# Moving three modulation products from the softmax attention to between the gate/up units of the next feed-forward

## The chip, the cores and the metric

One core of one Trainium2 chip runs the whole program. The metric is the device time of one execution in microseconds (us), the median of several runs. TensorE multiplies matrices (PE in the profile, PEld its weight loads), VectorE (DVE), ScalarE (ACT) and GpSimd (POOL) work on elements, SyncE (SP) issues the weight transfers from memory.

## What is computed

Two transformer-like stacks run on 256 tokens of width 1024. Before each sub-layer of the first stack, `adaln` turns the conditioning vector c into a shift, a scale and a gate of 1024 values each:

```
def adaln(c, w, b):
    m = jax.nn.silu(c.astype(jnp.float32)) @ w + b
    shift, scale, gate = jnp.split(m, 3, axis=-1)
    return shift[:, None, :], scale[:, None, :], gate[:, None, :]
...
            sh, sc, g = adaln(c, e_mod_mix_w[j], e_mod_mix_b[j])
            h = rmsnorm(x, e_norm_mix[j]) * (1.0 + sc) + sh
            y = even_mixer(h, e_w_in[j], e_fox_fb[j], e_gla_w2[j], e_gla_b2[j], e_gla_norm[j], e_w_o[j])
            x = x + (g * y).astype(x.dtype)
            sh, sc, g = adaln(c, e_mod_ffn_w[j], e_mod_ffn_b[j])
            h = rmsnorm(x, e_norm_ffn[j]) * (1.0 + sc) + sh
            y = swiglu(h, e_ffn_gate[j], e_ffn_up[j], e_ffn_down[j])
            x = x + (g * y).astype(x.dtype)
...
            sh, sc, g = adaln(c, o_mod_mix_w[j], o_mod_mix_b[j])
            h = rmsnorm(x, o_norm_mix[j]) * (1.0 + sc) + sh
```

There are four such `adaln` (even mixer, even feed-forward, odd mixer, odd feed-forward). The even mixer holds a softmax attention with 8 heads ("FOX") beside a linear attention; the odd mixer is a state-space model (S5).

## The kernel before

**Modulations.** The four `adaln` products are cut into 24 units, numbered 0 to 23, six for each `adaln` (two for the shift, two for the scale, two for the gate). One unit is 512 columns of the weight: two loads of 1 MB into one set of the ring, eight instructions of VectorE that multiply the eight blocks of rows by silu(c) and add them up (`products_in_place`, one instruction on L3168 and seven on L3171, called rows below), four column sums on TensorE (`mod_in_attention` on L1367, or `modulation` and `mod_sums` on L1343), and the bias (`mod_out`). Units 10 and 11 are the gate of the even feed-forward, 12 and 13 the shift of the odd mixer, 14 and 15 its scale, 16 and 17 its gate.

**The ring.** All weights go through a ring of three sets of two slots. Every stage takes whole units of the ring in one fixed order over the whole program (`STAGE_UNITS`, `Unit`). SP issues the loads of unit c after TensorE is done with unit c - 3 (`freed`), in the program's order, so a load that has to wait holds back everything behind it on SP.

**The stretch at hand**, in order: the input products of the even mixer with units 4 to 9; the linear attention; the softmax attention with units 10 to 14; the output product (two units, L1267) with unit 15; the even feed-forward; S5.

**The softmax attention** (`attention(FOX, ...)`) is a pipeline over 11 steps. In step s TensorE does the scores of head s (L1551, L1553), turns the probabilities of head s - 2 (L1566), and multiplies those of head s - 3 with the values (L1581, L1582). VectorE takes the maxima of head s (L3401), then divides head s - 1 by its sum (L3410, L3413). In steps 0 and 1 VectorE also ends the linear attention (`gla_end`, L3506 to L3512). Between the steps the modulations are spread by hand: unit 10's eight rows before step 0, then from step 2 on five rows a step (`OM_ROWS`, 32 rows for units 11 to 14), and the sums of the five units on TensorE after steps 3, 5, 7, 8 and 10 (`OM_SUMS`).

**The gate/up units.** The even feed-forward has eleven gate/up units (gate 0 to gate 10) and four down units. Weights and inputs are split in a rounded high part and the rest. For gate i, ScalarE makes the high part of each slot (L2449), VectorE the low part (`even_low`, L3287), TensorE does 12 passes of 8 products (L1395, L1399, L1403), ScalarE the silu (L2576), VectorE the product of gate and up (L3281). VectorE's order in `step(i)` is: low part of slot 0 of gate i + 1, product of gate i, low part of slot 1 of gate i + 1.

**S5's weights.** GpSimd works on them beside the gate/up units (`s5_weights`): after gate 0 it clears an area (L995), then builds the powers of the first half of the input matrix (`b_powers(0)`, L1069 to L1077), then a table of angles (L1091 to L1098), then `b_powers(1)`. TensorE transposes the results (`b_turned`, L1673) after gates 4, 5, 6 and 7 (first half, two chunks of the sixteen each) and after gate 10 (second half):

```
    BT_AFTER = {4: (0, 1), 5: (2, 3), 6: (4, 5), 7: (6, 7), 10: (8, 9, 10, 11)}
...
            def b_turned(c):
                m, n = divmod(c, 2)
                h, first = divmod(4 * m, 16)
                pe.wait_ge(bw_ready, h + 1)
```

The raw matrix comes in two halves, whose transfers (`b_half_in`, L835) stand on SP's queue right behind the loads of gate 3 and of gate 8, and `b_powers` waits for them (`raw_in`):

```
                        for s, name in enumerate(("e_ffn_gate", "e_ffn_up")):
                            load(u, s, w3(name, 0)[:, :, i * COLS:(i + 1) * COLS])
                        if i in (3, 8):
                            b_half_in((3, 8).index(i))
```

Of the kernel before, what the change touches and what calls it, by code (L numbers as in the profile page):

```python
# [10 lines left out]
ALU = mybir.AluOpType  # L11
# [6 lines left out]
KD = D // P  # L18
# [3 lines left out]
GU_UNITS = FF // COLS  # L22
# [5 lines left out]


STAGE_UNITS = dict(  # L30
    mod_em=4, even_in=13, mod_om=5, s5_prep=0, even_out=3, even_ffn=15 + 4, s5_tab=0, s5_in=2, s5_glu=4, s5_out=4,
    moe=15 * E_EXP, final=0, ffn1_0=15, ssd_in=17, ssd_out=4, ffn2_0=16, ple_0=2, ffn1_1=15, na_in=6, na_out=2,
    ffn2_1=16, ple_1=2)
ORDER = list(STAGE_UNITS)
# [35 lines left out]
def program(nc, A, out, stages=ORDER):  # L70
    base, n_units = {}, 0
# [52 lines left out]
    vc = sb("vc", [P, 5, P])  # L124
# [6 lines left out]
    bank_sum, bank_x = banks[7], banks[6]  # L131
# [587 lines left out]

    IN_MODS, OM_MODS, OUT_MOD = 4, 10, 15
    EF_UNITS = [("gate", n) for n in range(GU_UNITS)]
    EF_UNITS += [("mod", 16), ("down", 0), ("mod", 17), ("down", 1), ("mod", 18), ("down", 2), ("mod", 19), ("down", 3)]
    S5_UNITS = [("s5_glu", 0, "glu", 0), ("s5_glu", 1, "mod", 20), ("s5_glu", 2, "glu", 1), ("s5_glu", 3, "mod", 21),
                ("s5_out", 0, "out", 0), ("s5_out", 1, "mod", 22), ("s5_out", 2, "out", 1), ("s5_out", 3, "mod", 23)]


    OM_SUMS = (3, 5, 7, 8, 10)
    OM_ROWS = [(n, k) for n in range(1, 5) for k in range(KD)]  # L730
    mod_count = lambda n: KD * n
    mods_flat = mods[:, :, :].rearrange("p m c -> p (m c)")

    def gate_unit(n):
        return Unit(base["even_ffn"] + EF_UNITS.index(("gate", n)))
    even_high = lambda s: high_area(64 + KD * s, KD)
# [18 lines left out]
    with nc.Block() as block:  # L755
# [476 lines left out]
        def _(pe):  # L1232
# [309 lines left out]
            def attention(at, banks_ready):  # L1542
# [43 lines left out]
                for step in range(at.heads + 3):  # L1586
# [6 lines left out]
                    if at is FOX and step in OM_SUMS:  # L1593
                        mod_om(OM_SUMS.index(step))

# [1531 lines left out]
        def _(ve):  # L3127
# [57 lines left out]
            def mod_gain(m, last):  # L3185

                name = ("e_norm_mix", "e_norm_ffn", "o_norm_mix", "o_norm_ffn")[m]
                if last is not None:
                    ve.wait_ge(evac, last + 1)
                nc.vector.scalar_tensor_tensor(out=gains[:, m, :], in0=mods[:, m, KD:2 * KD], scalar=1.0,  # L3190
                                               in1=vcol(name, 0, KD), op0=ALU.add, op1=ALU.mult).then_inc(mod_ready, 1)
# [24 lines left out]
            def even_ffn():  # L3216
                first = base["even_ffn"]
                shift = NORMS["ef"][2]

                def step(u, i):  # L3220
                    if i + 1 < GU_UNITS:
                        even_low(i + 1, 0)
                    ve.wait_ge(gate_steps, silus[0] + i + 1)
                    gate_times_up(u, i)
                    if i + 1 < GU_UNITS:
                        even_low(i + 1, 1)

                norm("ef")
                for k in range(KD):
                    ve.wait_ge(h_high, k + 1)  # L3230
                    nc.vector.scalar_tensor_tensor(out=h_lo[:, k, :], in0=hT[:, k, :], scalar=shift(k), in1=as_f(h_hi[:, k, :]),
                                                   op0=ALU.add, op1=ALU.subtract).then_inc(h_low, 1)
                for at, (kind, i) in enumerate(EF_UNITS):
                    u = Unit(first + at)

                    if kind == "down" and at + 1 < len(EF_UNITS):
                        products_in_place(Unit(first + at + 1), mod_count(EF_UNITS[at + 1][1]))
                    if kind == "down" and i == 0:
                        c_widened()
                    if kind == "mod" and i == 18:  # L3240
                        c_times_powers()
                    if kind == "gate":
                        step(u, i)
                        if i == GU_UNITS - 2:
                            products_in_place(Unit(first + at + 2), mod_count(EF_UNITS[at + 2][1]))
                    if kind == "mod":
                        mod_out(u, i, banks[2 * u.r])
                    if kind == "down":
                        ve.wait_ge(unit_done, u.at(1))
                        add_to_x(u, i, lambda k: mods[:, 1, 16 + k:17 + k])  # L3250
                        if i == 0:
                            mod_gain(2, base["even_out"] + 2)
                silus[0] += GU_UNITS

            def add_to_x(u, i, gate):
# [138 lines left out]
            def attention(at, meanwhile=None):  # L3394
                def maxima(h):
                    g = at.first + h
                    ve.wait_ge(score_ready, g + 1)
                    if h >= PROBS:
                        ve.wait_ge(prob_tr, g - PROBS + 1)
                    for a in range(2):  # L3400
                        tally.up(nc.vector.tensor_tensor_reduce(  # L3401
                            out=like(probs[:, h % PROBS, at.span(a)], at.mask(h, a)), in0=like(banks[h % 2][:, at.span(a)], at.mask(h, a)),
                            in1=at.mask(h, a), scale=1.0,
                            scalar=-3e38, op0=ALU.add, op1=ALU.max, accum_out=row_max[:, h % 2, a:a + 1]))
                    tally.wait(ve)
                    nc.vector.tensor_scalar(row_max[:, h % 2, :], row_max[:, h % 2, :], -1.0, None, ALU.mult).then_inc(score_max, 1)

                def divide(h):
                    ve.wait_ge(prob_exp, at.first + h + 1)
                    tally.up(nc.vector.reciprocal(row_inv[:, h % 2, :], row_sum[:, h % 2, :]))  # L3410
                    tally.wait(ve)
                    for a in range(2):
                        ins = nc.vector.tensor_scalar(probs[:, h % PROBS, at.span(a)], probs[:, h % PROBS, at.span(a)],  # L3413
                                                      row_inv[:, h % 2, a:a + 1], None, ALU.mult)
                    ins.then_inc(prob_ready, 1)

                for step in range(at.heads + 1):
                    if step < at.heads:
                        maxima(step)
                    if step >= 1:  # L3420
                        divide(step - 1)
                    if at is FOX and step < 2:
                        meanwhile(step)
                    if at is FOX and step >= 2:
                        for n, k in OM_ROWS[5 * (step - 2):5 * (step - 1)]:
                            mod_om(n, (k,))

            def even_mixer():
# [59 lines left out]
                at = 4 * IN_MODS  # L3488
# [12 lines left out]
                def gla_end(j):  # L3501
# [13 lines left out]
                attention(FOX, gla_end)  # L3515
                ve.wait_ge(unit_done, base["mod_om"] + STAGE_UNITS["mod_om"])
                at = 4 * OM_MODS
                nc.vector.tensor_tensor(mods_flat[:, at:at + 20], bank_sum[:, 0:20], vc[:, 2, at:at + 20], ALU.add)\
                    .then_inc(evac, STAGE_UNITS["mod_om"])

            def s5_prep():
# [681 lines left out]
```

## Time and profile before

| | before |
|---|---|
| median of 3 runs | 2948.47 us (2945.54 to 2949.32) |
| profiled execution | 2949.95 us, span 2948.2 us |
| TensorE busy | 2819.5 us, 96% of the span |
| VectorE busy | 1947.4 us, 66% |
| ScalarE busy | 1403.0 us, 48% |
| GpSimd busy | 279.4 us, 9% |
| mean granted TensorE clock | 0.970 |

The profiled execution is one of its own; all times of a view count from the start of its span. A view's row of the time line gives the start of a group of equal instructions, the time it took, the engine, the line of the code, what it writes and reads, how many there were, and in brackets the idle time ahead of it with what ended it. TensorE runs at one of two levels; PEclk is the mean granted share of the upper one, 2.4 GHz.

### The profile page before, as it was taken

Reading aid. Unit: us, or ns where it says so; the run is one execution under the profiler, and the core shown is the slowest. Engines: PE = TensorE matmul, PEld = TensorE weight load, DVE = VectorE, ACT = ScalarE, POOL = GpSimd, SP = SyncE. Lnnn points to the kernel's source line nnn. Section 1 sums busy time; section 2 is a strip of 40 time slices with the busy share of each in tenths; the row PEclk is TensorE's granted clock in tenths of the full one; section 3 lists DMA queues with packets and bytes.
Section 4 is the critical chain, followed back from the end, with each engine's and each line's share of the span. In section 5 each row is a group of like instructions: output and inputs, shape, how many; then the busy total and the mean of one; then the engine's idle time right before and its main releaser. Section 6 shows DMA issues by size and latency. Waiting matters only on the chain.

```text
span 2948.2 us, 39664 instructions
## 1 busy us (share of the span) xinstructions
PE 2819.5 (96%) x15582; PEld 2447.0 (83%) x15583; DVE 1947.4 (66%) x2308; ACT 1403.0 (48%) x1568; POOL 279.4 (9%) x248
## 2 busy tenths in 40 slices
PE   6988999998999999999998999999999999998999
PEld 5768988887888888888877888888888988896888
DVE  5475453546898889887454773785477577485775
ACT  2222431316777777776343552343555455335554
POOL 1003861400000000000001000012100010010000
PEclk8969999998999999999999999999999999999999
DMA  8845664365999999998453563433356456472553
GB/s 265 275 143 156 185 214 135 99 228 202 337 361 351 340 342 362 350 341 305 171 198 102 176 210 119 142 115 115 117 192 212 139 172 209 154 184 81 177 187 111
DMA packets 504828, 609.70 MB, mean 207 GB/s; under 512 B 50201, under 2 KB 371836, under 8 KB 504700
## 3 DMA queue, kind: packets, MB, share of 16 engines
q1 hardware_dynamic: 502224, 606.82, 61.6%
q8 instruction: 94, 1.54, 0.2%
q10 hardware_dynamic: 2476, 1.06, 0.1%
q14 instruction: 34, 0.28, 0.0%
HBM read 605.75 MB, written 1.05 MB: 206 GB/s over the span
## 4 chain that ended last, share of the span: by engine, by line
PE 81%; DVE 7%; DMA 4%; issue 3%; ACT 3%; POOL 2%; SPq 0%; DVEq 0%; ACTq 0%; POOLq 0%
PE bank L1450 13%; PE bank L2038 7%; PE bank L1454 7%; PE bank L1442 7%; PE bank L1884 4%; PE bank L1888 4%; PE bank L1897 4%; PE bank L1267 3%; PE bank L1319 3%; PE bank L1797 3%; PE bank L1946 2%; PE bank L1937 2%; DMA ring<-in_o_exp_down 2%; PE bank L1938 2%; PE bank L1802 1%
## 5 line engine op out<-in xcount | busy, mean ns | idle before, releaser
L3287 DVE TENSOR_TENSOR ring_r<-ring,store_area_r 128x2048 fp32r<-128x2048 f32 (+1 forms) x344 | 809.1, 2380 | 216.5 <-ACT store_area_r L2449 213.6
L2449 ACT ACTIVATE store_area_r<-ring 128x2048 fp32r<-128x2048 f32 (+1 forms) x344 | 670.5, 1974 | 222.7 <-PE bank L1454 57.2
L1450 PE MATMUL bank<-hT_sq_r,store_area_r 128*128 128x512 f32 x1376 | 348.5, 395 | 0.6 <-DVE ring_r L3287 0.6
L1450 PEld LDWEIGHTS bank<-hT_sq_r,store_area_r 128*128 128x128 f32 x1376 | 250.0, 191 | 46.0 <-DVE ring_r L3287 0.9
L2038 PE MATMUL bank<-hT,ring 128*128 128x256 f32 x1024 | 229.9, 380 | 0.0
L3743 DVE TENSOR_TENSOR ring_r<-ring,store_area_r 128x3072 fp32r<-128x3072 f32 x64 | 195.0, 3088 | 49.2 <-ACT store_area_r L2882 49.2
L2038 PEld LDWEIGHTS bank<-hT,ring 128*128 128x128 f32 x1024 | 190.8, 190 | 27.1 <-issue 3.1
L1454 PEld LDWEIGHTS bank<-hT_sq_r,ring_r 128*128 128x128 f32 x1376 | 187.9, 191 | 13.5
L2882 ACT ACTIVATE store_area_r<-ring 128x3072 fp32r<-128x3072 f32 x64 | 163.5, 2561 | 74.5 <-DMA ring<-in_o_exp_down 57.4
L1454 PE MATMUL bank<-hT_sq_r,ring_r 128*128 128x256 f32 x1376 | 191.9, 282 | 0.0
L1193 POOL TENSOR_TENSOR silu_g<-silu_g 128x768 f32<-128x768 f32 (+2 forms) x14 | 29.9, 2134 | 1706.8 <-ACT silu_g L2461 1336.3
L1884 PE MATMUL bank<-store_area_r 128*128 128x512 f32 x624 | 160.4, 399 | 4.1 <-issue 4.1
L1888 PE MATMUL bank<-store_area_r 128*128 128x512 f32 x624 | 155.3, 391 | 0.0
L1897 PE MATMUL bank<-ring_r,store_area_r 128*128 128x512 f32 x616 | 152.5, 390 | 0.0
L1888 PEld LDWEIGHTS bank<-store_area_r 128*128 128x128 f32 x624 | 118.0, 189 | 25.2
L1884 PEld LDWEIGHTS bank<-store_area_r 128*128 128x128 f32 x624 | 115.1, 190 | 28.0 <-issue 4.3
L1897 PEld LDWEIGHTS bank<-ring_r,store_area_r 128*128 128x128 f32 x616 | 115.2, 188 | 23.7
L1450 PE MATMUL bank<-act_both_r,store_area_r 128*128 128x512 f32 x528 | 126.2, 391 | 3.2 <-DVE act_both_r L3331 3.2
L1937 PE MATMUL bank<-store_area_r,act_r 128*128 128x512 f32 x308 | 122.7, 398 | 0.5 <-DVE act_r L3750 0.5
L1938 PE MATMUL bank<-store_area_r,act_r 128*128 128x512 f32 x308 | 120.2, 390 | 0.0
L1450 PEld LDWEIGHTS bank<-act_both_r,store_area_r 128*128 128x128 f32 x528 | 97.0, 188 | 23.5 <-DVE act_both_r L3331 4.9
L3171 DVE SCALAR_TENSOR_TENSOR ring<-ring,csil 128x512 f32<-128x512 f32 x140 | 112.7, 805 | 4.8
(560 smaller groups left out, 4811.3 us busy)
## 6 DMA issues: line engine op xcount, KB each, us to landing
ring<-in_o_exp_gate SPq DMA_DIRECT2D x88, 1024.0 KB, 7.1
ring<-in_o_exp_up SPq DMA_DIRECT2D x88, 1024.0 KB, 7.2
ring<-in_ffn_w_gu SPq DMA_DIRECT2D x88, 1024.0 KB, 6.7
ring<-in_o_exp_down SPq DMA_DIRECT2D x32, 1536.0 KB, 8.5
ring<-in_ffn_w_down SPq DMA_DIRECT2D x32, 1408.0 KB, 8.7
ring<-in_o_exp_down SPq DMA_DIRECT2D x32, 1280.0 KB, 11.3
ring<-in_ssd_w_in SPq DMA_DIRECT2D x32, 1024.0 KB, 6.9
ring<-in_e_mod_mix_w SPq DMA_DIRECT2D x12, 1024.0 KB, 9.1
```

The lines of the kernel that those rows point to most:

```text
L1442: i = mm(out, w(k), x(k), start=(p == k == 0), stop=(p == 2 and k == blocks - 1))
L1450: mm(bank[:, :], w_hi(k), x_both(k), start=(start and k == blocks[0]), stop=False)
L1454: i = mm(bank[:, half * T:(half + 1) * T], w_lo(k), x_hi(k), start=False, stop=(stop and k == blocks[-1]))
L1884: mm(out, xg_r[:, k, HIGH], moe_cols(i, k, high_place(u)), start=(k == 0), stop=False)
L1888: mm(out, xg_r[:, k, LOW], moe_cols(i, k, high_place(u)), start=False, stop=False)
L1897: ins = mm(moe_out(banks[2 * u.r], i), xg_r[:, k, HIGH], moe_low(u, i, k), start=False, stop=(k == KD - 1))
L1937: mm(out, act_r[:, k, HIGH], high[:, j, :], start=(k == 0), stop=False)
L1938: mm(out, act_r[:, k, LOW], high[:, j, :], start=False, stop=False)
L2038: ins = mm(dense_bank(i, s)[:, half * T:(half + 1) * T], slot(u, s, KD)[:, k, half * P:(half + 1) * P], h(k), start=(k == 0), stop=(k == K ...
L2449: activation(dst, slot(u, s, kk), ACT.Copy).then_inc(w_high, 1)
L3287: nc.vector.tensor_tensor(slot(u, s, kk, rounded=True), slot(u, s, kk), as_f(high), ALU.subtract).then_inc(w_low, 1)
L3743: vec.tensor_tensor(down_wide(u, rounded=True)[:, j:j + m, :], down_wide(u)[:, j:j + m, :], as_f(down_high_wide(i)[:, j:j + m, :]), ALU.su ...
```

## The change

Units 13, 14 and 15 leave the attention and the output product. The attention keeps units 10 and 11 (sums after steps 3 and 8, two rows a step for unit 11), the output product takes unit 12 in place of 15, and units 13, 14 and 15 follow gates 1, 4 and 7, each with its own unit of the ring. VectorE does the eight rows of such a unit right after `step` of the gate before (after gate 0, 3 and 6). The attention has three units of the ring fewer and the feed-forward three more, so that all later units keep their places.

```
-    mod_em=4, even_in=13, mod_om=5, s5_prep=0, even_out=3, even_ffn=15 + 4, s5_tab=0, s5_in=2, s5_glu=4, s5_out=4,
+    mod_em=4, even_in=13, mod_om=2, s5_prep=0, even_out=3, even_ffn=15 + 7, s5_tab=0, s5_in=2, s5_glu=4, s5_out=4,
...
-    IN_MODS, OM_MODS, OUT_MOD = 4, 10, 15
-    EF_UNITS = [("gate", n) for n in range(GU_UNITS)]
+    IN_MODS, OM_MODS, OUT_MOD = 4, 10, 12
+    EF_UNITS = []
+    for n in range(GU_UNITS):
+        EF_UNITS += [("gate", n)] + ([("mod", 13 + n // 3)] if n in (1, 4, 7) else [])
     EF_UNITS += [("mod", 16), ("down", 0), ("mod", 17), ("down", 1), ("mod", 18), ("down", 2), ("mod", 19), ("down", 3)]
...
-    OM_SUMS = (3, 5, 7, 8, 10)
-    OM_ROWS = [(n, k) for n in range(1, 5) for k in range(KD)]
+    OM_SUMS = (3, 8)
+    OM_ROWS = [(1, k) for k in range(KD)]
...
                     if kind == "gate":
                         step(u, i)
-                        if i == GU_UNITS - 2:
+                        if EF_UNITS[at + 1][0] == "gate" and EF_UNITS[at + 2][0] == "mod":
                             products_in_place(Unit(first + at + 2), mod_count(EF_UNITS[at + 2][1]))
...
                         if i == 0:
-                            mod_gain(2, base["even_out"] + 2)
+                            mod_gain(2, first + EF_UNITS.index(("mod", 15)))
...
                     if at is FOX and step >= 2:
-                        for n, k in OM_ROWS[5 * (step - 2):5 * (step - 1)]:
+                        for n, k in OM_ROWS[2 * (step - 2):2 * (step - 1)]:
                             mod_om(n, (k,))
...
-                nc.vector.tensor_tensor(mods_flat[:, at:at + 20], bank_sum[:, 0:20], vc[:, 2, at:at + 20], ALU.add)\
+                nc.vector.tensor_tensor(mods_flat[:, at:at + 8], bank_sum[:, 0:8], vc[:, 2, at:at + 8], ALU.add)\
                     .then_inc(evac, STAGE_UNITS["mod_om"])
```

## Rows read from the trace of the kernel before

**Rows 1.** The page, part 4: engines on the chain that ended last.
```profile
PE 81%; DVE 7%; DMA 4%; issue 3%; ACT 3%; POOL 2%; SPq 0%; DVEq 0%; ACTq 0%; POOLq 0%
```

**Rows 2.** Windows: attention in two parts, gates 1 to 4; busy us, clock, DMA.
```profile
168.20:193.60 25.40, 20.92 (x66) 12.49 (x65) 22.49 (x54) 8.19 (x26) 0.00 (x0) 0.67 0.18 59
193.60:208.50 14.90, 12.09 (x62) 8.08 (x61) 14.21 (x40) 4.16 (x17) 0.00 (x0) 0.96 0.65 207
...
278.60:324.50 45.90, 45.90 (x384) 45.83 (x382) 22.50 (x12) 17.24 (x12) 36.61 (x33) 1.00 0.64 190
```

**Rows 3.** Time line of SP's queue around the loads of gates 3 and 4.
```profile
278.59 0.37 SPq L764 DMA_DIRECT2D ring<-in_e_ffn_gate  x1
...
279.63 1.31 SPq L835 DMA_DIRECT2D std<-in_o_b_re  x1
280.98 6.63 SPq L835 DMA_DIRECT2D std<-in_o_b_im  x1
290.11 0.37 SPq L764 DMA_DIRECT2D ring<-in_e_ffn_gate  x1
```

**Rows 4.** Time line of GpSimd: first and last instructions of `b_powers(0)` and of `b_powers(1)`.
```profile
290.30 0.62 POOL L1069 TENSOR_TENSOR store_area<-std,store_area 128x256 f32<-128x256 f32 x1 [8.17 <-DMA std<-in_o_b_im]
...
319.38 5.08 POOL L1077 TENSOR_TENSOR store_area<-store_area 64x256 f32<-64x256 f32 x4
...
363.01 0.62 POOL L1069 TENSOR_TENSOR store_area<-std,store_area 128x256 f32<-128x256 f32 x1 [7.58 <-PE bank L1673]
...
392.92 4.50 POOL L1077 TENSOR_TENSOR store_area<-store_area 64x256 f32<-64x256 f32 x4
```

**Rows 5.** Time line of TensorE: transposes after gates 4 and 10, sums of unit 16.
```profile
324.51 1.09 PE L1673 MATMUL bank<-ident,store_area 128*128 128x128 f32 x8
...
397.48 1.09 PE L1673 MATMUL bank<-ident,store_area 128*128 128x128 f32 x8 [0.16 <-POOL store_area L1077]
...
399.87 0.95 PE L1343 MATMUL bank<-ones,ring 128*128 128x1 f32 x8
```

**Rows 6.** Time line of VectorE, rows of two successive attention steps.
```profile
193.31 3.90 DVE L3171 SCALAR_TENSOR_TENSOR ring<-ring,csil 128x512 f32<-128x512 f32 x5
...
198.53 0.75 DVE L3171 SCALAR_TENSOR_TENSOR ring<-ring,csil 128x512 f32<-128x512 f32 x1
```

**Rows 7.** Time line of TensorE: attention steps, then the output product.
```profile
187.77 0.79 PE L1551 MATMUL bank<-store_area 64*128 64x128 f32 x2
...
193.62 0.60 PE L1551 MATMUL bank<-store_area 64*128 64x128 f32 x2
...
196.95 1.05 PE L1367 MATMUL bank<-ones,ring 128*128 128x1 f32 x8
197.93 0.48 PE L1551 MATMUL bank<-store_area 64*128 64x128 f32 x2
...
199.92 0.49 PE L1566 MATMUL bank<-ident,store_area 128*128 128x128 f32 x3
...
201.14 0.48 PE L1551 MATMUL bank<-store_area 64*128 64x128 f32 x2
...
218.22 15.52 PE L1267 MATMUL bank<-act,ring 128*128 128x256 f32 x64 [0.39 <-issue]
...
234.15 14.08 PE L1267 MATMUL bank<-act,ring 128*128 128x256 f32 x64
```

**Rows 8.** Time line of VectorE: a low part after gate 0, rows of unit 16.
```profile
281.02 2.29 DVE L3287 TENSOR_TENSOR ring_r<-ring,store_area_r 128x2048 fp32r<-128x2048 f32 x1 [1.11 <-ACT store_area_r L2449]
...
391.37 7.40 DVE L3171 SCALAR_TENSOR_TENSOR ring<-ring,csil 128x512 f32<-128x512 f32 x7
```

**Rows 9.** DMA issues of 276 to 292 us: median us to landing is last.
```profile
ring<-in_e_ffn_gate SPq DMA_DIRECT2D x2, 1024.0 KB, 5.3
```

**Rows 10.** Time line of TensorE: restart after an idle time ahead of the feed-forward.
```profile
252.79 1.84 PE L1343 MATMUL bank<-ones,ring 128*128 128x1 f32 x8 [4.56 <-DVE ring L3171]
254.49 5.79 PE L1329 MATMUL bank<-sq,ones 128*128 128x256 f32 x16
```

## The prediction, on record before the changed kernel ran

> **What bounds the kernel now.** I read the page's chain first: four fifths of the span lie on TensorE [rows 1], so a change pays where TensorE idles, or runs at its lower level, on the chain. Then windows by stage. In the attention VectorE is busy 22.49 of 25.40 us and 14.21 of 14.90 [rows 2]: it sets the pace, and TensorE waits for it between the heads. In gates 1 to 4 it is the other way round: TensorE busy 45.90 of 45.90 at the full clock, VectorE 22.50, the transfers at 0.64 of their time [rows 2]. By these windows the change takes work from an engine that is full to the same engine where it is half idle. Then the time lines of the other engines in the gate stage, because there the moved units also take places in the ring and on SP's queue. The reader is to see three things: a gate takes 290.11 - 278.59 = 11.52 us [rows 3]; GpSimd starts `b_powers(0)` when its transfer has landed, at 290.30, and ends at 319.38 + 5.08 = 324.46 [rows 4]; TensorE's first transposes of that result start at 324.51 [rows 5]. GpSimd's half is ready 0.05 us before TensorE wants it: no slack at all, though TensorE shows no wait there.
>
> **What the attention gives.** 24 of its 32 spread rows go (and unit 15's eight in the output product become unit 12's). Five rows take 3.90 us, 0.78 each; the rest of VectorE's step, from 197.21 to 198.53, 1.3 [rows 6]. So its step falls from 5.2 us to 1.3, or 2.9 with two rows, and TensorE becomes the limit: a step of it at the full clock without sums is 201.14 - 197.93 = 3.21 us, of which the scores are 1.99 and the rest 1.22 [rows 7].
>
> Up to 193.62, the start of step 5, TensorE was already the limit (its step there, from 187.77, took 5.85 at the lower level of 1.2 GHz) [rows 7], so I change nothing before it. From there: step 5 without sums 3.33 (193.62 to 196.95) [rows 7], steps 6 and 7 twice 3.21, to 203.37. Step 8: 1.22, the sums of unit 11 at 0.98 (196.95 to 197.93), and an estimated 0.5 of waiting for the division of head 6, to 206.1. Steps 9 and 10 without scores: 1.22 and two thirds of it, 0.8, to 208.1; the copy of the last heads 0.5, an estimate too. The output product starts at 208.6 in place of 218.22: -9.6. In it TensorE should find itself at the full level already: its first unit took 15.52 where the second took 14.08 [rows 7], another -1.4. **Attention: -11.0**, with bounds of -12 and -8 (each of the last steps 0.8 longer).
>
> The loads allow it. The first output unit's is now issued before the attention and the second's after unit 10's sums, at 187.8. What follows (load of gate 0, its parts, unit 12's rows, the norm) hangs on the end of the first output unit as before and comes 11 us earlier as a whole.
>
> **What the gate stage costs in place.** Three units of eight rows, four sums and one addition each.
>
> - VectorE: after gate 0 it ends its low part at 283.3 [rows 8]; eight rows at 0.78 end at 289.6, before gate 1 ends at 290.11, and the next low part 2.3 us later, when TensorE has done unit 13's sums (0.95 [rows 5]) and the first pass of gate 2 (0.96, a twelfth of 11.52). Nothing is lost, with a slack of 0.1 to 0.3; if it is late, TensorE waits that much, three times.
> - TensorE: sums 0.95 each, of which 0.1 overlap: 0.9. Unit 13's come before the transposes and vanish in the wait below; units 14 and 15 cost 1.8, less the 0.16 that TensorE waited for GpSimd after gate 10 [rows 5]: **+1.6**.
> - Loads: 6 MB more in the stage, 0.64 busy; a gate's load now follows the end of the gate two before it, 11.5 us ahead, mostly. Slot 0 is wanted half a gate later (5.8 us), when ScalarE has time for it, and a slot landed in 5.3 [rows 9]. On SP, gate 4's load stands behind the two issues of the raw half, which hold the queue until 280.98 + 6.63 = 287.6, 9 us after the gate [rows 3]; it is wanted 17 to 18 after it. Taken at nothing; without that cover TensorE would wait as long as a load is late.
>
> **What the moved place in the ring costs.** Gate 3 was the fourth unit of its stage, so its load waited for gate 0. With unit 13 ahead of it, it is the fifth and waits for gate 1. Behind it on SP stands the raw first half for `b_powers(0)` [rows 3]: it is issued a whole gate later, 11.52 us. GpSimd waits for nothing else there (8.17 us of idle time ended by this transfer [rows 4]), so `b_powers(0)` starts at end of gate 0 + 11.52 + 11.71 and takes 34.16 us, ending 57.4 us after gate 0. TensorE wants it 45.9 after gate 0 (324.51 - 278.59), or 46.8 with unit 13's sums. It idles 10.6 us, and the stage is behind by the whole **+11.5**.
>
> Is GpSimd's 34.16 the same? During it VectorE will do one low part fewer and the eight rows of unit 14 more. `b_powers(1)` ran beside just such a set, unit 16's rows, and took 363.01 to 397.42, 34.4 [rows 4]; VectorE's seven rows took 7.40 then in place of 5.5 [rows 8]. So +0.3 at most, and unit 14's rows end while TensorE waits anyway. The Trainium skill, SBUF — State Buffer, section "Who interferes with whom", says that a VectorE instruction with two inputs in SBUF and a GpSimd one that reads SBUF exclude each other for the whole instruction. The trace agrees that both get longer, but they take turns.
>
> After an idle time the clock is at its lower level. Ahead of the feed-forward, after 4.56 us of idling, the sums took 1.84 (0.95 at the full level) and 16 products 5.79 (16 x 0.22 = 3.5 at the full level) [rows 5, 7, 10]: 3.2 us lost. In the gate stage work is denser; I take **+2.5**, bounds 0 and 4.
>
> Later in the stage the delay isn't paid twice. The second half (behind gate 8, now freed by gate 6) is issued at the end of gate 6 and lands some 11.7 later; TensorE's transposes after gate 7, for which `b_powers(1)` waits too, come 13.3 later (0.9 + 11.52 + 0.9). Slack 1.6; the table of angles ends before. Then 34.4 of GpSimd stand against three gates and unit 15's sums, 35.4.
>
> **Sum.** -11.0 + 1.6 + 11.5 + 2.5 = +4.6 us. The profiled execution took 2949.95 (span 2948.2), 1.5 above the median of 2948.47; on the median it gives 2953.1, and I say 2953. What a measurement of this kernel can tell from no change is about 0.2%, 5.9 us: the attention's gain is real, and the feed-forward gives it back.
>
> **Rivals.**
>
> 1. *The late transfer is hidden.* If `b_powers(0)` ended in time, because it runs faster or the transposes wait for less than I read, the sum would be -11.0 + 2.7 = -8.3: 2940, faster. For it: no wait shows in the trace of before at 324.51. Against it: 0.05 us of slack and an 11.5 us later start. It decides from the point where GpSimd's half takes under 24 us.
> 2. *VectorE's rows shut GpSimd out.* If unit 14's eight rows (6.2 us) ran back to back and GpSimd stood still, `b_powers(0)` would end about 4 us later than I say (6.2 less the 2.1 of the low part that falls away): +8.7, 2957. For it: both engines' instructions get longer beside each other [rows 4, 8]. Against it: the 34.4 beside unit 16's rows. The rule of the Trainium skill's SBUF — State Buffer named above, taken to its end, gives this case.
> 3. *The attention does not get shorter.* If TensorE stayed at the lower level from 193.62 on, each step would take 5.85 in place of 3.21 and the output product would start later than now, by about 4 us: with the stage's +15.6, 2967 or more. For it: TensorE holds less work per step. Against it: in the window from 193.60, clock 0.96, TensorE was busy 12.09 of 14.90 [rows 2], and it will be busier.
>
> **Chances.** My forecast 0.76 (its own range 2949.5 to 2957.5; about a third of it lies above 2954.4, where slower begins); the rivals 0.08, 0.10 and 0.06. Faster 0.08, same 0.53 (0.52 + 0.01), slower 0.39 (0.24 + 0.09 + 0.06). The range leaves out rival 1 and rival 3 and reaches to the end of the second and to a stall shorter by 4 and an attention better by 1: 2945 to 2960.
>
> **What would show it.** Right: the output product starts 9 to 10 us earlier; TensorE idles some 10 us ahead of the transposes after gate 4, released by GpSimd's L1077; GpSimd's first L1069 starts 23 us after the end of gate 0 instead of 11.7; the products after that run at half speed for some microseconds; no wait of TensorE for VectorE's low parts; 0.9 us between gates 7 and 8. Wrong: no idle time there, a start of the output product after 212, or a wait for GpSimd also after gate 10.

## The result, and the profile after

The changed kernel took 2954.42 us (median of 15 runs, 2950.2 to 2959.4), the kernel before 2948.47 beside it (15 runs): a ratio of 1.0023, with an interval of 1.0016 to 1.003. It is slower by 5.95 us, 0.2%, and the interval does not include 1. The size is just that of the 0.2% (5.9 us) which the prediction took for the least that a measurement of this kernel can tell. The profiled execution took 2955.49 us with a span of 2953.7, 5.5 above that of before. TensorE is busy 2816.7 us, VectorE 1949.2, GpSimd 271.7; the mean granted clock is 0.971.

The page's chain of the changed kernel answers to [rows 1] and is much the same, so the answer must come from the stages:

```profile
PE 81%; DVE 7%; DMA 4%; ACT 3%; issue 3%; POOL 2%; SPq 0%; DVEq 0%; ACTq 0%; POOLq 0%
```

Windows of the changed kernel, with the columns of [rows 2] (length; busy us of TensorE, its weight loads, VectorE, ScalarE, GpSimd; granted clock; DMA share; GB/s): the attention in two parts, then unit 13's sums with gates 2 to 4, the wait, gate 5 with the transposes and sums ahead of it, gate 6.

```profile
165.10:190.50 25.40, 20.93 (x67) 12.49 (x66) 19.73 (x50) 8.54 (x27) 0.00 (x0) 0.64 0.19 61
190.50:205.40 14.90, 14.24 (x59) 8.85 (x58) 7.29 (x31) 5.21 (x19) 0.00 (x0) 0.81 0.12 38
278.60:313.90 35.30, 35.30 (x297) 35.30 (x296) 21.61 (x16) 12.95 (x9) 22.55 (x23) 1.00 0.85 246
313.90:325.50 11.60, 0.34 (x3) 0.13 (x2) 8.09 (x6) 2.40 (x2) 11.30 (x10) 0.72 0.57 181
325.50:342.10 16.60, 16.55 (x112) 16.55 (x113) 2.45 (x2) 3.11 (x3) 15.79 (x12) 0.78 0.40 128
342.10:355.40 13.30, 13.30 (x115) 13.30 (x114) 5.58 (x4) 5.93 (x7) 7.71 (x6) 1.00 0.48 159
```

VectorE no longer fills the second part of the attention (7.29 of 14.90 in place of 14.21), and TensorE does (14.24 in place of 12.09). But 11.60 us have come in which TensorE does next to nothing while GpSimd is busy 11.30, and the gate behind them runs at a clock of 0.78.

How much of the attention's time was waiting for VectorE? TensorE's time line of the kernel before, behind the steps of [rows 7], has the longest wait of that part and two of the sums that left it:

```profile
208.53 0.90 PE L1566 MATMUL bank<-ident,store_area 128*128 128x128 f32 x3 [2.45 <-DVE store_area L3413]
...
210.84 1.87 PE L1367 MATMUL bank<-ones,ring 128*128 128x1 f32 x8
...
215.96 1.87 PE L1367 MATMUL bank<-ones,ring 128*128 128x1 f32 x8
```

From 187.77 to 203.3 TensorE had no gap; behind that it waited some 3 us for VectorE in all, and 2.45 is the most of it. The rest of what the attention gives is mostly TensorE's own: sums that it no longer does there, and the lower clock level behind that wait (the sums take 1.87 us in place of 1.05). The prediction read from VectorE's busy share that it sets the pace. That is true of the end of the attention, and of two waits near its start (2.94 and 1.54 us) that the changed kernel has as well.

TensorE's time line of the changed kernel, against [rows 5], [rows 7] and [rows 10]: the first attention scores and steps, the output product, the restart, the stage's transposes.

```profile
165.06 0.49 PE L1553 MATMUL bank<-store_area 64*128 64x128 f32 x2
...
190.48 0.79 PE L1553 MATMUL bank<-store_area 64*128 64x128 f32 x2
...
196.31 0.48 PE L1553 MATMUL bank<-store_area 64*128 64x128 f32 x2
...
199.52 0.48 PE L1553 MATMUL bank<-store_area 64*128 64x128 f32 x2
...
208.16 14.08 PE L1269 MATMUL bank<-act,ring 128*128 128x256 f32 x64 [0.47 <-ACT act L2631]
...
241.62 1.84 PE L1345 MATMUL bank<-ones,ring 128*128 128x1 f32 x8 [4.89 <-DVE ring L3173]
...
325.56 1.97 PE L1675 MATMUL bank<-ident,store_area 128*128 128x128 f32 x8 [11.32 <-POOL store_area L1079]
327.31 1.71 PE L1345 MATMUL bank<-ones,ring 128*128 128x1 f32 x8
328.88 2.05 PE L1397 MATMUL bank<-hT_sq_r,store_area_r 128*128 128x256 f32 x8
...
342.17 1.03 PE L1675 MATMUL bank<-ident,store_area 128*128 128x128 f32 x8
...
403.28 1.03 PE L1675 MATMUL bank<-ident,store_area 128*128 128x128 f32 x8
```

SP's queue, against [rows 3] (267.31 is the end of gate 0, 278.83 that of gate 1):

```profile
267.31 0.37 SPq L766 DMA_DIRECT2D ring<-in_e_ffn_gate  x1
...
278.83 0.37 SPq L766 DMA_DIRECT2D ring<-in_e_ffn_gate  x1
...
279.86 1.53 SPq L837 DMA_DIRECT2D std<-in_o_b_re  x1
281.43 5.55 SPq L837 DMA_DIRECT2D std<-in_o_b_im  x1
```

GpSimd, against [rows 4]: first and last instructions of both halves.

```profile
290.59 0.62 POOL L1071 TENSOR_TENSOR store_area<-std,store_area 128x256 f32<-128x256 f32 x1 [19.73 <-DMA std<-in_o_b_im]
...
322.62 2.88 POOL L1079 TENSOR_TENSOR store_area<-store_area 64x256 f32<-64x256 f32 x4
...
368.22 0.62 POOL L1071 TENSOR_TENSOR store_area<-std,store_area 128x256 f32<-128x256 f32 x1 [18.08 <-PE bank L1675]
...
397.34 4.24 POOL L1079 TENSOR_TENSOR store_area<-store_area 64x256 f32<-64x256 f32 x4
```

VectorE, against [rows 6] and [rows 8]: rows of an attention step; rows of unit 13 and the low part behind them; rows of unit 14.

```profile
195.74 1.53 DVE L3173 SCALAR_TENSOR_TENSOR ring<-ring,csil 128x512 f32<-128x512 f32 x2
...
272.47 5.47 DVE L3173 SCALAR_TENSOR_TENSOR ring<-ring,csil 128x512 f32<-128x512 f32 x7
277.86 2.28 DVE L3289 TENSOR_TENSOR ring_r<-ring,store_area_r 128x2048 fp32r<-128x2048 f32 x1
...
308.61 7.63 DVE L3173 SCALAR_TENSOR_TENSOR ring<-ring,csil 128x512 f32<-128x512 f32 x7
```

And the loads of gates 1 to 3 and their neighbours, against [rows 9]:

```profile
ring<-in_e_ffn_gate SPq DMA_DIRECT2D x3, 1024.0 KB, 5.4
```

The reader is to see one chain. The first raw transfer for GpSimd is issued behind gate 1's end in place of gate 0's (279.86, 12.55 after 267.31; before 1.04 after). GpSimd's first product starts 23.28 us after gate 0 (before 11.71), its half ends at 325.50, and TensorE's transposes start at 325.56 after 11.32 us of idling. The first eight then take 1.97 instead of 1.09, and it is 16.61 us to the next transposes, which a gate with its sums does in 13.3 at the full level (13.34 in e8, below). VectorE's two rows a step take 1.53 us in place of five for 3.90, TensorE shows no wait for unit 13's rows or for the low part behind them, a gate's load lands in 5.4 us as before, and the restart ahead of the feed-forward (4.89 of idle time, then 1.84) is that of [rows 10].

**A finer ruler than the medians.** The start of the attention scatters by 4 us between executions, whatever the kernel. Two distances leave it out: from the first attention scores (165.06) to the end of gate 0 (267.31), and from there to the transposes after gate 10 (403.28). The first still differs by up to 4.4 us between two traces of one kernel, the second by 0.4 at most. The second is set against 119.06, the mean of the two traces of the kernel before. b2 and a2 are second traces of the kernel before and of the changed one (2949.78 and 2955.11 us, one run each).

> The kernel before unchanged, for a second trace: how much the start of the attention (168.2 us), the stretch from there to the first transposes of the second half (229.3 us) and the rest (2550.7 us) differ from one execution to the next. Theory: up to some 3 us each, so that a profiled span alone can't tell 5 us. Rival: under 0.5 us each, then the later parts of the other kernels' traces differ because of their edits.

> The changed kernel again, for a second trace. Theory: TensorE idles 10.5 to 12 us ahead of the transposes after gate 4 again, GpSimd's first product 23.3 us after gate 0; the attention up to the output product 43.1 us, or 40.5 where the clock rises one step earlier.

Between the two traces of the kernel before, the start of the attention differs by 3.3 us, the stretch from there to the transposes after gate 10 by 4.7 and the rest by 1.5, so one profiled span alone can't tell 5 us. a2 came as expected: 11.05 us of idling, GpSimd's first product 23.14 us after gate 0, 40.30 us from the scores to the output product.

e1 to e10 are the experiments below.

| kernel | scores to gate 0's end | gate 0's end to transposes after gate 10 | second, against before |
|---|---|---|---|
| before, b2 | 110.4, 114.8 | 118.9, 119.2 | |
| after, a2 | 102.3, 99.5 | 136.0, 135.8 | +16.8 |
| e2 | 110.5 | 129.7 | +10.6 |
| e1, e9 | 102.5, 102.3 | 125.0, 124.9 | +5.9 |
| e6, e10 | 102.5, 100.2 | 121.2, 121.2 | +2.1 |
| e3 | 99.9 | 128.2 | +9.1 |
| e4 | 102.5 | 128.0 | +8.9 |
| e5 | 99.5 | 141.9 | +22.8 |
| e8 | 102.2 | 132.8 | +13.7 |
| e7 | 101.1 | 120.4 | +1.3 |

In the first column the three traces with the attention of before (before, b2, e2) have a mean of 111.9, the ten with the changed one (all others but e7) 101.3, which is 10.6 less. With +16.8 that makes +6.2; measured were +5.95. So close a fit is partly chance, since each mean mixes traces in which the clock rose at different steps (see below).

### The profile page after: what moved, and what is told of

The parts are those of the page before. It is cut to its first block, busy times and chain, and to the rows that moved or that the text cites. A ratio compares the mean times of both kernels' runs of the same rounds, so it can differ in the third digit from the quotient of the medians.

```text
span 2953.7 us, 39670 instructions
## 1 busy us (share of the span) xinstructions
PE 2816.7 (95%) x15582; PEld 2445.1 (83%) x15583; DVE 1949.2 (66%) x2311; ACT 1403.5 (48%) x1568; POOL 271.7 (9%) x248
## 3 DMA queue, kind: packets, MB, share of 16 engines
q8 instruction: 94, 1.54, 0.2%
HBM read 605.75 MB, written 1.05 MB: 205 GB/s over the span
## 4 chain that ended last, share of the span: by engine, by line
PE 81%; DVE 7%; DMA 4%; ACT 3%; issue 3%; POOL 2%; SPq 0%; DVEq 0%; ACTq 0%; POOLq 0%
PE bank L1452 13%; PE bank L2040 7%; PE bank L1456 7%; PE bank L1444 7%; PE bank L1886 4%; PE bank L1890 4%; PE bank L1899 4%; PE bank L1269 3%; PE bank L1321 3%; PE bank L1799 3%; PE bank L1948 2%; DMA ring<-in_o_exp_down 2%; PE bank L1939 2%; PE bank L1940 2%; PE bank L1804 1%
## 6 DMA issues: line engine op xcount, KB each, us to landing
ring<-in_o_exp_down SPq DMA_DIRECT2D x32, 1280.0 KB, 11.5
```

## The experiments

**e1 and e9: the raw half in its old place in time.** The first raw half is issued behind gate 2's load instead of gate 3's, so it waits for gate 0 again; nothing else differs from the changed kernel.

```diff
-                        if i in (3, 8):
-                            b_half_in((3, 8).index(i))
+                        if i in (2, 8):
+                            b_half_in((2, 8).index(i))
```

> The changed kernel with one edit: the raw first half of the input matrix stands on SP's queue behind gate 2's load instead of gate 3's. Gate 2 now waits for gate 0, as gate 3 did in the kernel before, so the half is issued at the same distance from gate 0 as before. My theory (the late transfer starves GpSimd, and TensorE waits for GpSimd after gate 4): GpSimd's first product 11.7 us after gate 0 instead of 23.3, the 11.3 us of idle time ahead of the transposes shrinks to 0 to 1.5 us (unit 14's rows still meet the end of the first half), no fall of the clock; 2948.5 - 11.5 + 2.5 + 0.5 = 2940, range 2938 to 2943. Rival (TensorE loses the time to VectorE's rows between the gates, wherever the half is issued): idle time stays at 8 us or more, 2952 to 2955. Rival (the attention's gain is an effect of the profiled run alone): 2948 to 2951.

Measured: 2940.54 us against 2948.61, ratio 0.9974 (0.9965 to 0.9984). One number in a tuple takes 14 us from the changed kernel and makes it faster than before. TensorE's time line of e1:

```profile
315.93 1.09 PE L1675 MATMUL bank<-ident,store_area 128*128 128x128 f32 x8 [0.16 <-POOL store_area L1079]
...
318.02 1.02 PE L1345 MATMUL bank<-ones,ring 128*128 128x1 f32 x8 [1.00 <-DVE ring L3173]
...
320.55 1.88 PE L1401 MATMUL bank<-hT_sq_r,ring_r 128*128 128x256 f32 x8 [0.45 <-DVE ring_r L3289]
322.23 1.91 PE L1405 MATMUL bank<-hT_sq_r,store_area_r 128*128 128x256 f32 x8
...
332.69 1.04 PE L1675 MATMUL bank<-ident,store_area 128*128 128x128 f32 x8
```

The wait for GpSimd is 0.16 us. Now another shows that the long one had covered: unit 14's sums wait 1.00 us for VectorE's rows, the next passes 0.45 for the low part queued behind these, and then eight products take 1.9 us instead of 1.12. To the next transposes it is 16.76 us, no less than in the changed kernel. The time is in its range, but a fall of the clock was not expected. VectorE's time line of e1 has those rows:

```profile
309.82 8.05 DVE L3173 SCALAR_TENSOR_TENSOR ring<-ring,csil 128x512 f32<-128x512 f32 x7
```

And GpSimd's has its half beside them:

```profile
280.32 1.85 POOL L1071 TENSOR_TENSOR store_area<-std,store_area 128x256 f32<-128x256 f32 x1 [7.93 <-DMA std<-in_o_b_im]
...
311.38 4.50 POOL L1079 TENSOR_TENSOR store_area<-store_area 64x256 f32<-64x256 f32 x4
```

Seven rows take 8.05 us beside GpSimd's half, which takes 35.6 itself; unit 13's, while GpSimd is idle, took 5.47. The same kernel was run again as e9, beside e8 and e10:

> The kernel with the half behind gate 2 again, on the same chip as the next one, and a second trace of it. Theory: unit 14's rows beside GpSimd make TensorE wait 1 us and now and then lower the clock; 2940.5 again, range 2938.5 to 2942.5, and gate 5 between 11.5 and 13.8 us.

Measured: 2942.88 us against 2949.08, 0.9977 (0.9967 to 0.9986), 0.4 above the range; the same two waits, 0.99 and 0.45, and 16.76 us once more.

**e2: the delay alone.** The kernel before, with its raw half behind gate 4's load, so that it waits for gate 1; all modulations stay where they were.

```diff
-                        if i in (3, 8):
-                            b_half_in((3, 8).index(i))
+                        if i in (4, 8):
+                            b_half_in((4, 8).index(i))
```

> The kernel before with one edit: the raw first half stands behind gate 4's load instead of gate 3's, so it is issued 11.5 us later; no modulation is moved. My theory: the whole loss of the changed kernel's feed-forward but for the sums, that is 11.5 us of idle time less nothing, and some 3 us at the lower clock level after it: 2948.5 + 14.5 = 2963, range 2959 to 2965. Rival (the wait needs VectorE's moved rows beside GpSimd): under 4 us, 2948 to 2953.

Measured: 2959.63 us against 2948.61, 1.0041 (1.0027 to 1.0055): +11.0. TensorE and GpSimd of e2:

```profile
332.33 1.97 PE L1673 MATMUL bank<-ident,store_area 128*128 128x128 f32 x8 [9.15 <-POOL store_area L1077]
```
```profile
300.17 0.62 POOL L1069 TENSOR_TENSOR store_area<-std,store_area 128x256 f32<-128x256 f32 x1 [19.49 <-DMA std<-in_o_b_im]
...
329.39 2.88 POOL L1077 TENSOR_TENSOR store_area<-store_area 64x256 f32<-64x256 f32 x4
```

The wait comes without any unit between the gates. It is 9.15 us because GpSimd's half took only 32.1 here. I had taken its length for a constant; it depends on what VectorE does beside it. Six low parts fell into the half of the kernel before (34.2), five into this one, and five with unit 14's rows into that of the changed kernel (34.9). It lost less to the clock, too: to the next transposes it is 13.99 us, 1.5 over the 12.45 of before, where the changed kernel lost 3.3 (e8, below).

**e3 and e4: two other ways around the wait.** e3 leaves the transfer late and asks for its result a gate later; e4 puts units 13 to 15 after gates 4, 6 and 8, so that gate 3's load is the fourth of the stage again.

```diff
-    BT_AFTER = {4: (0, 1), 5: (2, 3), 6: (4, 5), 7: (6, 7), 10: (8, 9, 10, 11)}
+    BT_AFTER = {5: (0, 1, 2, 3), 6: (4, 5), 7: (6, 7), 10: (8, 9, 10, 11)}
```


> The changed kernel with one edit: the first four chunks are transposed after gate 5 (before: two after gate 4, two after gate 5), so TensorE has gate 5 to do while GpSimd ends; the half is as late as in the changed kernel. My theory: GpSimd ends 58.2 us after gate 0, gate 5 some 59.3 after it: idle time under 1 us, some 0.7 us for copies between four chunks in a row, no fall of the clock: 2940, range 2937 to 2943. Rival (GpSimd isn't what TensorE lacks): 2952 to 2957.


```diff
-        EF_UNITS += [("gate", n)] + ([("mod", 13 + n // 3)] if n in (1, 4, 7) else [])
+        EF_UNITS += [("gate", n)] + ([("mod", 11 + n // 2)] if n in (4, 6, 8) else [])
```


> The changed kernel with units 13, 14 and 15 after gates 4, 6 and 8 instead of 1, 4 and 7: gate 3 keeps its place in the ring, so the half behind it is issued at the old distance from gate 0. Three units of rows and sums are still in the gate stage. My theory: no long wait after gate 4; unit 13's rows meet the end of the first half and unit 15's the second half on GpSimd, about 1 us of idle time each: 2948.5 - 11.5 + 2.7 + 2 = 2942, range 2939 to 2945. Rival (rows between the gates cost TensorE the time): 2951 to 2956. Rival (VectorE's rows shut GpSimd out for their whole time): 6 us each, two long waits, 2949 to 2953.

Measured: e3 2945.88 us, ratio 0.9996 (0.9986 to 1.0005); e4 2944.03, 0.9985 (0.9976 to 0.9994). e4 came in its range; e3 is 3 us above its own and can't be told from the kernel before. Both lose the long wait, both keep small ones. In e3 the sums waited 1.81 us for unit 14's rows, and the doubled transposes 2.19 for ScalarE's copy of the ones before. In e4 each of the three units stands where GpSimd or the low parts keep VectorE, and each makes TensorE wait (1.00, 0.96 and 1.25 us). TensorE's time line of e4 (the first of the three) is worth setting beside e1's:

```profile
315.05 1.02 PE L1345 MATMUL bank<-ones,ring 128*128 128x1 f32 x8 [1.00 <-DVE ring L3173]
...
317.57 1.21 PE L1401 MATMUL bank<-hT_sq_r,ring_r 128*128 128x256 f32 x8 [0.45 <-DVE ring_r L3289]
```

The two waits are e1's to the hundredth; the products behind them keep their speed.

**e5 and e8: what the clock costs.** In the wait of the changed kernel TensorE multiplies ones, with no use for the result: 48 products in e5, 24 in e8. The delay stays, the idling goes.

```diff
+                        if i == 4:
+                            for _ in range(48):
+                                mm(bank_x[:, 0:T], ones[:, 0:P], ones[:, :], start=True, stop=True)
```

> The changed kernel with 48 extra products of TensorE (128x256, ones by ones, some 0.22 us each, 10.6 us in all, result unused) between gate 4 and the transposes that wait for GpSimd. They fill the idle time of 11.3 us with work that nobody needs, so the wait stays and only the fall of the clock should go. My theory (the wait costs 11.5 us and the lower clock level after it about 3 more): transposes, sums and gate 5 after the wait take 13.3 us instead of 16.6; 2954.4 - 3 = 2951.5, range 2949.5 to 2953.5. Rival (the clock after the wait costs nothing): unchanged or slower by what the filler overshoots, 2954 to 2956.

Measured: 2959.71 us against 2949.38, 1.0039 (1.0026 to 1.0053). That is outside the range. The filler was mis-sized: 48 products took 20.88 us, 9.6 more than the wait, so the time says nothing. Hence e8, with `range(24)`:

> The filler again at its right size: with 48 products it lasted 20.9 us (0.435 us each, since one product of 256 columns leaves two records of 0.22) and overshot the wait by some 9 us. Now 24 products, 10.4 us, in the idle time of 11.3. My theory: the wait stays, the clock stays at the upper level, transposes to transposes (after gate 4 to after gate 5) 13.3 us instead of 16.6: 2954.4 - 3.3 = 2951, range 2949 to 2953.5. Rival (the fall of the clock costs no time in the end): 2954 to 2956.

Measured: 2951.48 us against 2949.08, 1.001 (1.0 to 1.0021), 3 us less than the changed kernel's 2954.42 (measured at another time) with the same delay. TensorE of e8:

```profile
314.28 10.52 PE L1417 MATMUL bank<-ones 128*128 128x256 f32 x48
325.83 1.09 PE L1678 MATMUL bank<-ident,store_area 128*128 128x128 f32 x8 [1.03 <-POOL store_area L1079]
...
339.17 1.03 PE L1678 MATMUL bank<-ident,store_area 128*128 128x128 f32 x8
```

The transposes start as late as in the changed kernel, but the gate behind them takes 13.34 us, not 16.61: idling cost 3.3 us of clock on top of the delay.

**e6 and e10: unit 14's rows made small.** e1, in which VectorE multiplies only 8 columns of each slice of unit 14; its modulation is not computed in full.

```diff
-                w = lambda k: ring[:, 2 * u.r:2 * u.r + 2, k * COLS:(k + 1) * COLS]
+                narrow = before == mod_count(14)
+                w = lambda k: ring[:, 2 * u.r:2 * u.r + 2, k * COLS:k * COLS + (8 if narrow else COLS)]
```

> The kernel with the half behind gate 2, and of unit 14 only 8 of each slot's 256 columns are multiplied and added by VectorE's eight rows, so unit 14's modulation is not computed in full; its loads, sums, places and order are kept. In the trace of the kernel with the half behind gate 2, unit 14's rows ran beside GpSimd's first half (8.05 us for seven), TensorE waited 1.0 us for them and 0.45 us for the low part behind them, and gate 5 took 13.8 us instead of 11.5. My theory (these rows beside GpSimd are what is left of the stage's loss): no such wait, gate 5 in 11.5 us, the first half on GpSimd some 2 to 3 us shorter (35.6 before), in all 3 us less than the 2940.5 of that kernel: 2937.5, range 2935.5 to 2939.5. Rival (only the unit's sums and place cost, its rows nothing): 2940 to 2942. Rival (the rows shut GpSimd out for their whole time): the first half shorter by 6 us or more.

> The same with unit 14's rows on 8 of 256 columns (its modulation is not computed in full), again, beside the kernel it is to be compared with. Theory: 1 to 3 us under the run before it. Rival: the same within 1 us, in which case the rows' cost is below what these runs can tell.

Measured: e6 2940.49 us against 2949.38, 0.9971 (0.996 to 0.9982); e10 2938.78 against 2949.08, 0.9961 (0.9947 to 0.9975), 4.1 under e9, which was measured beside it. Both miss what was expected: e6 lies 1 us above its range, inside that of the rival by which the rows cost nothing, and e10 lies further under e9 than the 1 to 3 us. By the medians the rows cost between 0 (e6 against e1, measured at another time) and 4 us, which leaves that rival standing. The traces are clearer. TensorE of e10:

```profile
313.22 1.04 PE L1675 MATMUL bank<-ident,store_area 128*128 128x128 f32 x8
314.09 0.95 PE L1345 MATMUL bank<-ones,ring 128*128 128x1 f32 x8
...
326.50 1.03 PE L1675 MATMUL bank<-ident,store_area 128*128 128x128 f32 x8
```

No wait, and 13.28 us to the next transposes; e6 has the same 13.29. The whole stage is 121.15 us in both, against 124.95 in e1 and e9: with the half in time, unit 14's full rows cost 3.8 us of the stage. GpSimd's half took 33.3 us in e6 against 35.6 in e1.

**e7: two units between the gates instead of three.** From e1: unit 13 goes back to the output product, unit 12 to the attention (four rows a step, then two), and units 14 and 15 follow gates 1 and 7, so that no unit's rows fall beside GpSimd's first half.

```diff
...
-        EF_UNITS += [("gate", n)] + ([("mod", 13 + n // 3)] if n in (1, 4, 7) else [])
+        EF_UNITS += [("gate", n)] + ([("mod", 14 + n // 7)] if n in (1, 7) else [])
...
-    OM_SUMS = (3, 8)
-    OM_ROWS = [(1, k) for k in range(KD)]
+    OM_SUMS = (3, 5, 8)
+    OM_ROWS = [(n, k) for n in (1, 2) for k in range(KD)]
+    OM_UPTO = (0, 4, 8, 12, 14, 16)
...
```

> The kernel with the half behind gate 2, and only two units between the gates, 14 after gate 1 and 15 after gate 7, both with rows where GpSimd waits; unit 12 goes back into the attention (16 spread rows: four in steps 2 to 4, two in steps 5 and 6, sums after step 8), unit 13 stands in the output product. My theory: in the attention TensorE is the limit and VectorE has room for eight more rows, so they cost only unit 12's sums, about 1 us; the gate stage is left with two units' sums, 1.8 us, no wait for VectorE and no fall of the clock: 2948.6 - 10 + 1 + 1.6 less the second low step = 2938, range 2935 to 2941, a little under the kernel with the half behind gate 2. Rival (VectorE is the limit in the attention with 16 rows): the attention longer by 4 us or more, 2942 to 2946.

Measured: 2936.86 us against 2949.38, 0.9965 (0.9952 to 0.9979): faster than both kernels. TensorE of e7: the output product, the transposes after gates 4, 5 and 10.

```profile
207.00 14.08 PE L1270 MATMUL bank<-act,ring 128*128 128x256 f32 x64 [0.47 <-ACT act L2632]
...
313.71 1.10 PE L1676 MATMUL bank<-ident,store_area 128*128 128x128 f32 x8
...
326.15 1.04 PE L1676 MATMUL bank<-ident,store_area 128*128 128x128 f32 x8
...
387.25 1.04 PE L1676 MATMUL bank<-ident,store_area 128*128 128x128 f32 x8
```

With sixteen spread rows the first distance is 101.1 us, beside 99.5 to 100.2 in the four traces of eight rows in which the clock rose at the same step (a2, e3, e5, e10): 0.9 to 1.6 more, about what unit 12's sums take (0.98 in [rows 7]). TensorE's waits for VectorE are those of a2 (2.94, 1.53 and 0.47 us), so the eight rows more show no cost beyond that. The gate stage is only 1.3 us longer than before, and GpSimd's half meets no rows.

## Why the prediction was right

The chain of events came out as the prediction had it; what was off are sizes, and they add up to little.

- *The attention, -11.0.* Over the traces -10.6, but single pairs give -8.1 (the first: 102.25 against 110.38) to -15.3 (a2 against b2). The sum took from [rows 7] that the clock rises at step 5. In the first trace after the change it rose a step later (at 196.31), as in b2; in a2 it rose at step 5. A step at the lower level is worth 2.6. With the clock alike the way from the first scores to the output product fell by 9.7 both times (50.0 to 40.3 and 52.8 to 43.1), where the sum has 9.6. That the output product itself started 10.06 us earlier in the first pair (208.16 against 218.22) is luck: 3.15 of it is an earlier first score. The first output unit took the forecast 14.08.
- *Sums of units 14 and 15, +1.6.* e6 and e10, which have all three units and no wait, give +2.1 for the stage: the sums of unit 13 are in it too, as nothing hides them there. In the changed kernel +16.8 less 12.3 for the delay and 3.3 for the clock (both below) leaves 1.2.
- *The moved place in the ring, +11.5.* This is the step that decides, and it holds: GpSimd's start 23.28 us after gate 0 (23.2 predicted), TensorE's idle time 11.32 (10.6). To the transposes after gate 4 it is 58.25 us against 45.92, +12.3. The difference is GpSimd's half: 34.9 us and not the 34.16 that the sum used (it allowed for 0.3 more at most). e2 shows the delay without the units (+10.6 in the stage), e1 and e9 the units without the delay (+5.9): 16.5 together, against the +16.8 of both. That these two add up so well is chance: e2's delay is cheaper than the changed kernel's (a shorter half, 1.5 of clock in place of 3.3), and e1's units are 3.8 dearer than under the cover of the long wait. In the medians the two make +2.9 (11.0 - 8.1), 3 under the measured +5.95.
- *The clock, +2.5.* 3.3, by e8 (16.61 against 13.34 us), within the bounds of 0 and 4.
- *"Nothing is lost" to VectorE.* True of the changed kernel, and for unit 14 only because TensorE was waiting anyway, as the prediction said. Its price without that cover, which the prediction put at the lateness alone, is 1.45 us of waits and with the clock 3.8 us of the stage (e1, e9 against e6, e10).
- *The second half doesn't pay twice.* `b_powers(1)` ran from 368.22 to 401.58, 33.4 us, and ended 1.7 before the transposes after gate 10, which show no wait.

The rivals: the first (the transfer hidden) falls with the 11.32 us. The third (attention not shorter) falls with the -10.6. The second, VectorE's rows shutting GpSimd out, is there in kind but not in size. What one instruction does to the other shows best at a low part, in the time lines of VectorE and GpSimd of the changed kernel:

```profile
298.95 2.62 DVE L3289 TENSOR_TENSOR ring_r<-ring,store_area_r 128x2048 fp32r<-128x2048 f32 x1 [2.98 <-ACT store_area_r L2451]
```
```profile
299.37 2.67 POOL L1073 TENSOR_TENSOR store_area<-std,store_area 128x256 f32<-128x256 f32 x1
```

The low part, 2.29 us while GpSimd is idle, takes 2.62, and GpSimd's product, 0.62 otherwise, takes 2.67. So GpSimd's half is 34.2 and 34.0 us with six low parts and no row (before, b2), 32.1 with five and no row (e2), 34.9 with five and unit 14's rows: five against five, the rows cost it 2.8 us, not their whole 6.2. Full rows against narrow ones it is 2.3 and 2.7 (e1 and e9 against e6 and e10). The 2.1 that the prediction took off for a low part fewer is right to the tenth.

The Trainium skill, SBUF — State Buffer, section "SBUF: two separate sides", has a VectorE instruction with two inputs in SBUF and a GpSimd one that reads SBUF exclude each other: whichever starts first holds the pair of ports that they share for its whole instruction, and the other is blocked. The rows of the low part agree (2.05 us more for the product). Unit 14's rows fit turns from instruction to instruction, but with some overlap: seven take 7.63 us beside GpSimd's half in the changed kernel and 8.05 in e1, 1.09 and 1.15 each in place of 0.78, and GpSimd's products among them take 1.07; one after the other the two would take 0.78 + 0.62 = 1.40.

What stays open: the sums of the two columns (-10.6 and the stage's own) miss the measured medians by up to 3.4 us, in e1 most, with the measured time the lower in all but e2. The rest of the program, from the transposes after gate 10 to the end, took between 2545.0 and 2550.8 us in the traces, and two traces of one kernel differ there by 3.7 (e1 and e9). That scatter is large enough for the miss; whether it is the cause no run shows.

## What to carry to other kernels

Before a unit is put into a ring that an in-order queue fills, list everything issued behind the load that shifts by a place: here the costly thing was not the moved work but two transfers of 128 KB for GpSimd, which slid a whole gate with the load ahead of them, and moving their issue one load forward turned +6 us into -8. Read slack, not waits: a result that is ready 0.05 us before its reader shows no idle time and is still on the path. And take work from a full stage only until that engine stops setting the pace: with two units between the gates the attention kept its gain but for some 1 us for a unit's sums, and the third unit, whose rows fell beside GpSimd's half, cost 3.8 us where it went.

## What the runs showed of the hardware

- Behind the same two short waits of TensorE, 1.00 and 0.45 us with transposes and sums around them, the granted clock fell in e1 and in e9 (0.86 over the 12.2 us behind them in both; eight products of 1.12 us took 1.9) and stayed at 1.00 in e4. The rows don't show what differs.
- The clock rose from the lower level to the upper at the start of one attention step or of the next, in executions of one and the same kernel (scores to output product: 43.1 and 40.3 us after, 50.0 and 52.8 before).
- Idling of 11.32 us cost 3.3 us of clock behind it (16.61 us for a gate that takes 13.34 in e8), idling of 9.15 us cost 1.5 (e2, 13.99 against 12.45).
- A GpSimd product of 0.62 us took 2.67 when a low part of VectorE fell into it (at 299.37). Seven narrow rows of e6 (128x16 in place of 128x512) still took 4.43 us, 0.63 each, beside GpSimd's products, which stayed at 0.62.
- A product of 256 fp32 columns with a single start and stop leaves two records and took 0.435 us (20.88 us, 96 records for 48 products).
